# Cached attention inside the output projection's program, and the own tokens' convolution inside the own projections

### Which function is being tuned?

```python
# B: short convolution, then SiLU, over q, k and v (CONV_W = 4 taps)
xc = jnp.concatenate([conv_prefix.astype(qkv.dtype), qkv], axis=1)
conv_new = xc[:, xc.shape[1] - (CONV_W - 1):]
conv = sum(xcf[:, tap:tap + l] * cw[tap] for tap in range(CONV_W))
conv = jax.nn.silu(conv)
...
# A, new tokens: keys and values of the cache and the new rows
k_all = jnp.concatenate([k_cache.astype(F32), kf], axis=1)
v_all = jnp.concatenate([v_cache.astype(F32), vf], axis=1)
for win, dil in A_PATTERNS:
    parts.append(_dilated_gather(qf, k_all, v_all, slopes, dil, win // dil, buf))
...
y = jnp.concatenate([y_a, y_b, y_c, y_d], axis=-1) @ w_out[layer]
x = x + y
out = _rms(x, final_norm_w).astype(dt)
```

### What was edited?

The convolution moves out of the own mixers. VectorE now does it for q, k and v behind its share of the own projections, into buffers that are free by then; for that, the rows of the last group from before the own tokens are projected first, and TensorE and ScalarE do the halo and the last rows in the midst of the projections. The first part of the own mixers is put in a new order: the SiLU of q and k comes early, and the pooling's product, the exponential of k of the C branch, the copy of its transposed k and the gates' tanh come later. `attend_cache` now only hands its buffers on, and its work is done inside `finish`, between the first merges; the tile of new tokens goes last instead of first, and takes the cache's output from SBUF instead of DRAM. The diff, cut to its core:

```diff
+def own_convolved(io):
+    qk = io["work"][3][:, 0:4 * OWN].rearrange("p (n t) -> p n t", n=4)
+    v = io["work"][1][:, 2 * OWN:4 * OWN].rearrange("p (n t) -> p n t", n=2)
+    return [qk[:, n, :] for n in range(4)] + [v[:, n, :] for n in range(2)]
...
                            (*range(1, NT + 1), *QUERIES) if kind == "att" else range(1, NT + 1))]
-        units = [u for g in range(len(groups)) for u in [v for v in units if v[0] == g] + [(g, None)]]
+        last = len(groups) - 1
+        units = [u for g in range(len(groups)) for u in
+                 [(g, None)] * (g == last) + [v for v in units if v[0] == g] + [(g, None)] * (g < last)]
         ends = {g: max(n for n, u in enumerate(units) if u[0] == g) + 1 for g in range(len(groups))}
         TILE_ORDER = (1, 2, 3, 4, 0)
+        HALO_AFTER = ends[2]
         turn_of = {tile: n for n, tile in enumerate(TILE_ORDER)}
         att_units = [n for n, (g, tile) in enumerate(units) if groups[g][0] == "att" and tile is not None and tile > 0]
...
                 fetch_half_group(nc.sync, io, n)
-            by_tile = lambda name: io[name].rearrange("(t p) n -> p t n", p=P)
-            sp.dma_start(own_fm[:, FM_KV:FM_CQ, :], io["own_kv"]).then_inc(early, 16)
-            sp.dma_start(own_rows[:, :, 0:F_W], by_tile("own_z")).then_inc(early, 16)
-            sp.dma_start(own_rows[:, :, R_CI:R_CI + BW], by_tile("own_i")).then_inc(early, 16)
+                if n == 3:
+                    sp.dma_start(own_fm[:, FM_KV:FM_CQ, :], io["own_kv"]).then_inc(early, 16)
+                    sp.dma_start(own_rows[:, :, 0:F_W], by_tile("own_z")).then_inc(early, 16)
+                    sp.dma_start(own_rows[:, :, R_CI:R_CI + BW], by_tile("own_i")).then_inc(early, 16)
             ahead(sp)
...
+            def last_channels():
+                wait_taken(pe, units.index((1, None)))
+                pe.wait_ge(dve_taken, sum(by_dve(n) for n in range(len(units))))
+                pe.wait_ge(early, 48)
+                pe.wait_ge(loads, 32)
+                for n in range(FM_KV):
+                    cols = slice(OWN_GROUP + n * P, OWN_GROUP + (n + 1) * P)
+                    last = nc.tensor.transpose(halo_bank[:, n * EXTRA:(n + 1) * EXTRA], extra[:, cols], ident[0:EXTRA, 0:EXTRA])
+                last.then_inc(halo_ps, 1)
+                for n in range(3 * BW // P):
+                    last = nc.tensor.transpose(last_bank[n // 4][0:CONV - 1, n % 4 * P:(n % 4 + 1) * P],
+                                               own_fm[:, n, OWN:OWN + FM_LEAD], ident[:, :])
+                last.then_inc(halo_ps, 1)
             for n in range(len(units)):
                 project(n)
...
+                if n == HALO_AFTER:
+                    last_channels()
...
+            constants, out, taken = io["own_constants"], own_convolved(io), 0
+            convw = constants.convw
+            dve.wait_ge(constants.loads, 16 * constants.n_loads)
+            nc.vector.tensor_scalar(convw[:, :, :], convw[:, :, :], 0.5, None, ALU.mult).then_inc(taps_ready, 1)
+            dve.wait_ge(taps_ready, 1)
+            dve.wait_ge(early, 48)
+            for blocks in ((2, 3, 4, 5), (0, 1)):
+                if 0 in blocks:
+                    dve.wait_ge(dve_taken, sum(by_dve(n) for n in range(len(units))))
+                    dve.wait_ge(halo_taken, 1)
+                for tap in range(CONV):
+                    if tap:
+                        dve.wait_ge(convolved, taken)
+                    for n in blocks:
+                        src, wk = own_fm[:, n, tap:tap + OWN], convw[:, n, tap:tap + 1]
+                        ins = (nc.vector.scalar_tensor_tensor(out[n], src, wk, out[n], ALU.mult, ALU.add) if tap else
+                               nc.vector.tensor_scalar(out[n], src, wk, None, ALU.mult))
+                        ins.then_inc(convolved, 1)
+                        taken += 1
...
-        cv, kvc = sb("cv", [P, 6, OWN]), sb("kvc", [P, 6, OWN])
-        squares = cv[:, 0:4, :]
+        squares, kvc = sb("squares", [P, 4, OWN]), sb("kvc", [P, 6, OWN])
+        cv_qk = io["work"][3][:, 0:4 * OWN].rearrange("p (n t) -> p n t", n=4)
+        cv_v = io["work"][1][:, 2 * OWN:4 * OWN].rearrange("p (n t) -> p n t", n=2)
         gates, lns = sb("gates", [P, 2, OWN_UNITS]), sb("lns", [P, 2, OWN_UNITS])
...
             need(pe, "pT_ready", NT)
-            for t in range(NT):
-                for g in range(4):
-                    to = t % 2 * BW + g * D
-                    last = mm(T[:, 2 + t // 2, to:to + D], pT[:, t, g * P:(g + 1) * P], poolw[:, g, :], start=True, stop=True)
-            done(last, "poolw_ps")
-            need(pe, "kt_ready")
-            for pair in range(2):
-                for t in range(NT):
-                    last = nc.tensor.transpose(T[:, pair, t * P:(t + 1) * P], kt[:, t, pair * P:(pair + 1) * P], ident[:, :])
-            done(last, "kcT_ps")
-            need(pe, "gates_ready", 2)
-            need(pe, "gsel_ready")
-            need(pe, "G_ready")
-            mm(gc_ps, tri, gates[:, 0, :], start=True, stop=True)
-            mm(gl_ps, same, gates[:, 0, :], start=True, stop=True)
-            done(mm(egl_ps, ones[:, :], gsel[:, :, :].rearrange("p u c -> p (u c)"), start=True, stop=True), "sums_ps")
             need(pe, "silu_qk")
-            need(pe, "kcT_ready")
-            need(pe, "yD_ready")
...
+            need(pe, "gates_ready", 2)
+            need(pe, "gsel_ready")
+            need(pe, "G_ready")
+            mm(gc_ps, tri, gates[:, 0, :], start=True, stop=True)
+            mm(gl_ps, same, gates[:, 0, :], start=True, stop=True)
+            done(mm(egl_ps, ones[:, :], gsel[:, :, :].rearrange("p u c -> p (u c)"), start=True, stop=True), "sums_ps")
+            need(pe, "squares_ready", 1)
+            need(pe, "kt_ready")
+            for t in range(NT):
+                for pair in range(2):
+                    last = nc.tensor.transpose(T[:, t, (2 + pair) * P:(3 + pair) * P], kt[:, t, pair * P:(pair + 1) * P], ident[:, :])
+            done(last, "kcT_ps")
             def gram(n, first):
...
+            need(pe, "kcT_ready")
+            for t in range(NT):
+                for g in range(4):
+                    to = BW + g * D
+                    last = mm(T[:, t, to:to + D], pT[:, t, g * P:(g + 1) * P], poolw[:, g, :], start=True, stop=True)
+            done(last, "poolw_ps")
             need(pe, "silu_v")
+            need(pe, "yD_ready")
             for t in range(NT):
...
-            need(act, "lk_ready")
-            done(do(kt[:, :, :], kt[:, :, :], ACT.Exp), "kt_ready")
+            done(do(kvc[:, 0:4, :], cv_qk, ACT.Tanh), "tanh_qk")
             for n, t in enumerate(POOL_ORDER):
                 need(act, "pool_ps", n + 1)
                 done(do(pT[:, t, :], T[0:D, t, :], ACT.Copy), "pT_ready")
             need(act, "G_ps")
             done(do(G[:, :, :], K[:, :, :], ACT.Copy), "G_ready")
             done(do(qcT[:, :, :], fm[:, 6:8, FM_LEAD:], ACT.Tanh, scale=0.5), "qc_tanh")
-            for n, col in enumerate((R_GB, R_CG, R_DG)):
-                if n == 1:
-                    need(act, "kcT_ps")
-                    done(do(kcT[:, :, :], T[:, 0:2, :], ACT.Copy), "kcT_ready")
-                done(do(sg[:, :, n * BW:(n + 1) * BW], rows[:, :, col:col + BW], ACT.Tanh, scale=0.5), "gate_tanh")
-            need(act, "poolw_ps")
-            done(do(rows[:, :, R_DX:R_DX + BW], by_tile(T[:, 2:4, :]), ACT.Copy), "yD_ready")
-            need(act, "conv_qk", 4 * CONV)
-            done(do(kvc[:, 0:4, :], cv[:, 0:4, :], ACT.Tanh), "tanh_qk")
-            need(act, "conv_v", 2 * CONV - 1)
-            done(do(kvc[:, 4:6, :], cv[:, 4:6, :], ACT.Tanh), "tanh_v")
+            done(do(kvc[:, 4:6, :], cv_v, ACT.Tanh), "tanh_v")
             nc.scalar.preload_act_table_set("natural_log_exp_and_others")
+            need(act, "lk_ready")
+            done(do(kt[:, :, :], kt[:, :, :], ACT.Exp), "kt_ready")
             by_row = lambda n: squares[:, 2 * n:2 * n + 2, :].rearrange("p a t -> p (a t)").rearrange("p (t n) -> p t n", t=NT)
             need(act, "keys_ps")
...
+            need(act, "kcT_ps")
+            done(do(kcT[:, :, :].rearrange("p a (t n) -> p t a n", t=NT),
+                    T[:, :, BW:].rearrange("p t (a n) -> p t a n", a=2), ACT.Copy), "kcT_ready")
             c_decay(0)
             need(act, "lengths_ready", 1)
...
                 done(do(decay[:, :, :], decay[:, :, :], ACT.Exp), "decay_ready")
+            need(act, "poolw_ps")
+            act.wait_ge(io["stored"]["raw_rows"], 16)
+            done(do(rows[:, :, R_DX:R_DX + BW], T[:, :, BW:], ACT.Copy), "yD_ready")
             c_decay(1)
...
+                if k == 2:
+                    for n, col in enumerate((R_GB, R_CG, R_DG)):
+                        done(do(sg[:, :, n * BW:(n + 1) * BW], rows[:, :, col:col + BW], ACT.Tanh, scale=0.5), "gate_tanh")
+                    nc.scalar.preload_act_table_set("natural_log_exp_and_others")
```

(229 more changed lines are left out.)

251 lines of the change are left out of this document (34 added, 217 removed).

### What does the profiler show before the change?

The page is one execution under the profiler, slowest core; times in us unless marked ns, Lnnn a source line. Parts: engine busy times, 40 slices in busy tenths (PEclk is TensorE's granted clock), DMA queues, the critical chain, the costliest instruction groups (busy, mean ns, idle before and its releaser), DMA issues. The chain is left out here.

```text
span 1409.9 us, 45999 instructions; the slowest of 8 cores (1397.9 to 1409.9 us)
## 1 busy us (share of the span) xinstructions
PE 1200.5 (85%) x20753; PEld 1041.9 (74%) x20753; DVE 615.8 (44%) x1357; ACT 477.4 (34%) x994; POOL 301.7 (21%) x301
## 2 busy tenths in 40 slices
PE   3789899999999999999999997999655683696397
PEld 3679889889999999999999995676535562473165
DVE  3754455345345354354353213310785234461363
ACT  4643433442433333333333203221441103262342
POOL 0143034124133131231241000100632021012200
PEclk9899999899999999999999999999765555595699
DMA  8402111111201202102102144430000016174231
GB/s 225 150 33 62 33 60 35 61 33 33 77 18 62 62 19 77 47 33 77 48 33 65 36 131 104 138 120 2 7 3 6 4 48 165 63 238 124 74 112 60
DMA packets 74721, 97.80 MB, mean 69 GB/s; under 512 B 11079, under 2 KB 62549, under 8 KB 74390
## 3 DMA queue, kind: packets, MB, share of 16 engines
q1 hardware_dynamic: 71008, 89.46, 21.9%
q0 software_dynamic: 2208, 5.03, 1.0%
q10 hardware_dynamic: 1310, 0.37, 0.1%
HBM read 79.91 MB, written 15.49 MB: 68 GB/s over the span
## 5 line engine op out<-in xcount | busy, mean ns | idle before, releaser
L1496 PE MATMUL p_pj<-p_w_high,p_x_high 128*128 128x264 f32 (+3 forms) x704 | 221.6, 315 | 1.4 <-DVE p_w_low L1893 1.4
L1496 PE MATMUL p_pj<-p_x_high,p_w_high 128*128 128x256 f32 x672 | 202.2, 301 | 22.8 <-DVE p_w_low L1893 22.3
L1496 PE MATMUL p_pj<-p_w_low,p_x_high 128*128 128x264 f32 (+3 forms) x704 | 204.6, 291 | 0.1
L1496 PE MATMUL p_pj<-p_w_high,p_x_low 128*128 128x264 f32 (+3 forms) x704 | 204.3, 290 | 0.0
L1496 PE MATMUL p_pj<-p_x_high,p_w_low 128*128 128x256 f32 x672 | 190.4, 283 | 0.0
L1496 PE MATMUL p_pj<-p_x_low,p_w_high 128*128 128x256 f32 x672 | 190.1, 283 | 0.0
L1496 PEld LDWEIGHTS p_pj<-p_x_high,p_w_high 128*128 128x128 f32 x672 | 128.2, 191 | 26.3 <-issue 22.5
L1496 PEld LDWEIGHTS p_pj<-p_w_high,p_x_high 128*128 128x128 f32 (+1 forms) x704 | 133.4, 189 | 10.5 <-DVE p_w_low L1893 0.9
L1496 PEld LDWEIGHTS p_pj<-p_w_low,p_x_high 128*128 128x128 f32 (+1 forms) x704 | 133.8, 190 | 3.3
L1496 PEld LDWEIGHTS p_pj<-p_w_high,p_x_low 128*128 128x128 f32 (+1 forms) x704 | 133.9, 190 | 3.0 <-issue 0.2
L1496 PEld LDWEIGHTS p_pj<-p_x_low,p_w_high 128*128 128x128 f32 x672 | 128.5, 191 | 0.6
(11 more groups left out here) (577 smaller groups left out, 2443.1 us busy)
## 6 DMA issues: line engine op xcount, KB each, us to landing
p_x_raw<-in_x_fm SPq DMA_DIRECT2D x32, 512.0 KB, 7.2
p_x_rows<-in_x_rows SPq DMA_DIRECT2D x16, 1024.0 KB
work<-in_w_in SPq DMA_DIRECT2D x8, 1024.0 KB, 10.7
work<-in_w_in SPq DMA_DIRECT2D x12, 512.0 KB, 6.9
att_rows<-p_rows SPq DMA_DIRECT2D x20, 256.0 KB, 4.0
wo<-in_w_out SPq DMA_DIRECT2D x4, 1024.0 KB
c_kT<-att_rows SPq DMA_DIRECT2D x10, 256.0 KB, 6.7
work<-in_x_fm SPq DMA_DIRECT2D x2, 1024.0 KB, 12.6
```

The source lines that it names most:

```text
L1496: last = mm(out, lhs[a], rhs[b], start=start and n == 0, stop=stop and n == 2)
```

### How long did it take before?

| | before |
|---|---|
| median of 3 runs (us) | 1414.57 (1410.94 to 1483.92) |
| profiled execution: time / span of its slowest core (us) | 1411.68 / 1409.9 |
| PE busy in the span | 1200.5 us (85%) |
| DVE / ACT / POOL busy | 615.8 (44%) / 477.4 (34%) / 301.7 us (21%) |
| mean granted TensorE clock of core 3 | 0.883 |

### What was predicted before the run?

Where the change acts, VectorE and the two ends of programs were taken to set the pace, not TensorE. 16 + 3 - 3 + 4 = 20 us off 1414.6 gave 1394 us, range 1379 to 1408 us.

### Did it help?

Run time went down by 0.98%.

The kernel after takes 1397.91 us (median of 4 runs, 1397.41 to 1402.33) against 1415.95 us for the kernel before (median of 4, 1410.94 to 1483.92). One run of before, the one of 1483.92 us, was in a second, slower state and 5% above the fastest; such runs are left out of all ratios, and the ratio is then 0.9902, with a 95% interval of 0.9874 to 0.993. That is 13.9 us less, 9.9 to 17.8. The medians without that run, 1397.9 and 1414.6 us, lie 16.7 us apart, inside the same interval. The profiled execution took 1397.54 us, its slowest core 1395.7 us, the other cores 1378.4 to 1392.7 us.

What follows compares the result with a forecast made beforehand.

Steps and rivals of the forecast that it cites:

- the largest term: Start of the own mixers, up to the first reduction: some 16 us gained of 19.0 us of VectorE convolution.
- 16 of the 19 us are gained in the head: Own mixers before the first reduction: q and k's convolution leaves VectorE; decays, one activation and transposes then lead; 16 us gained.
- The gate activations give back 3 us: Own mixers' solve: gate activations put between two of its levels cost about 3 us.
- 3 us at the boundary: Projection program's tail before the mixers' first instruction: shrinks by 3 us with the halo work pulled ahead.
- A start of the projections 4 us earlier in the last program: Merged last program: loads, first merges and w_out's splitting overlap the cache's chain; first projection some 4 us earlier.
- The way in which the time was to end on the other side: Mixers and merged program: gates' table loads and cache's waits each cost over 10 us; about 1445 us, slower chance 0.04.

### Why was the prediction right, and where its steps missed?

The prediction said 1394 us, 1379 to 1408, within 2%. Measured were 1397.9 us, 13.9 us less than before where 20 us had been summed. The range and the verdict held; the reasons held in part, and that the largest term fitted is luck. The times of stages below are medians over the eight cores of a profiled execution. "Before" and "after" are the two kernels.

**The main cause.** The gain is made at the start of the own mixers, ahead of the first row-norm reduction, by two edits of which each needs the other: the convolution moves under the projections, where VectorE was idle for 56 us, and the tanh and SiLU of q and k move to the front of ScalarE's and VectorE's queues. With both, the first reduction comes 20.9 us after the mixers' start instead of 37.3, and the mixers take 164.5 us instead of 178.8. With the convolution moved and the old order of the queues, the first reduction came after 36.2 us, the mixers took 176.3 us, and the kernel took 2.5 us less than before (0.8 more to 5.8 less). With the new order but the convolution left in the mixers, these were 38.3 and 182.8 us, and the kernel was 6.0 us slower than before. Two chains of equal length stood in front of the tanh in before, 29.9 us after the mixers' start: VectorE's convolution, and ScalarE's own queue, which reached the tanh after 28.8 us in the median core even with the convolution gone. How long the second is goes with TensorE's granted clock: on the three of the eight cores where it returned to full speed early, the tanh came after 23.2 to 25.5 us and the convolution's leaving was by itself worth 4.5 to 6.8 us up to the reduction, not 1.1.

**"16 of the 19 us are gained in the head."** The number was nearly right, 16.4 us to the first reduction. The step behind it was wrong: the prediction gave the gain to the 19.0 us of convolution that leave VectorE, and named decays, an activation and transposes as what then leads. They do come right ahead of the reduction in after, but only with the new order. With the convolution gone and the old order kept, ScalarE's queue led, and the reduction came 1.1 us sooner. The prediction counted the new order only as a cost.

**"The gate activations give back 3 us."** A cost of this size is there, but elsewhere. From the first reduction to the triangular solve the mixers took 18.8 us before and 23.7 after, 4.9 us more; with the old order put back it was 18.5 us, and with the new order but the convolution left in the mixers 23.1 us, so it comes with the order. On core 3 the trace shows a new wait of 5.90 us of VectorE there, behind the pooling's product of 4.22 us and ScalarE's copy of it. The prediction did not look at the product's late place; no run moved that product alone. The gates' tanh with its two table loads cost nothing that shows: from the solve's start to the mixers' end three kernels with them in that place took 119.9, 119.9 and 123.8 us, against 122.7 before. On core 3 of after, ScalarE was idle for 10.94 us ahead of the copy in front of them and still idle for 4.16 us ahead of the next one.

**"3 us at the boundary."** This was right in size: from the last scaling of a projected tile by ScalarE (its start) to the mixers' first instruction the time was 7.1 us before and 4.2 us after, the same on all eight cores to 0.1 us. The mixers start at 989.3 us in the median core of after and at 991.9 us in that of before, 2.7 us sooner, while the cores of one execution differ by 8.0 us in before and 9.6 us in after.

**"A start of the projections 4 us earlier in the last program."** This missed: the median went from 41.1 to 41.6 us and the whole program from 107.3 to 106.8. The overlap is there, but the product with the cache's values, which stands ahead of the first projection, now starts 35.1 us after the program's start instead of 18.0. VectorE is asked for more ahead of the probabilities that it needs: two merges of the attention's parts, as the prediction said, and its half of w_out's low parts (w_out less its rounded copy), 4.63 us, which before ran under that product and now stands in front of it. With the probabilities copied ahead of the low parts the projection started 3.4 us sooner and the program took 102.7 us. A second delay was not tested by itself: the first three small VectorE instructions on the attention's parts took 0.72, 2.27 and 2.28 us while GpSimd was at its half of the low parts (9.28 us), where the same three took 0.16 to 0.17 us each in before.

What the merge alone did to the kernel was 1.7 us less, with an interval that takes in zero.

The sum in place of the forecast one, by the stages' medians: 16.4 up to the first reduction, less 4.9 from there to the solve, plus 2.8 behind it, plus 2.9 at the boundary, plus 0.5 in the last program, less 1.2 in the two programs between, is 16.5 us; the timed runs say 13.9, 9.9 to 17.8. The 2.8, the 0.5 and the 1.2 are within what executions with the same instructions differ by.

The way in which the time was to end on the other side, the gates and the cache's waits each costing over 10 us, did not happen. The nearest to it is the run with the convolution left in the mixers, which shows how the new order turns bad: an instruction put early in a queue holds up all behind it when its input is late. Its tanh waited 21.01 us for the convolution.

### What carries over to other kernels?

Before work is moved off a busy engine, ask what else its consumer stands behind: here the consumer's own in-order queue was as long as the producer's, and neither edit paid much without the other (2.5 us less with the move alone and 6.0 us more with the order alone, against 13.9 us less together). When instructions are put in a new order around a gain, look for what the moved ones now stand in front of. This forecast missed two: w_out's low parts, which a run with them moved back sized at 4.1 us of the last program, and the pooling's product, behind which the trace shows VectorE's new wait in a stretch that became 4.9 us longer, though no run moved it alone. Look at the granted clock of a stage too: the same start of the mixers took 19.3 to 24.8 us up to the reduction, by when TensorE's clock came back. Compare stages over all cores by their medians when the kernels' times spread as much as the terms that are to be sized.

### What did the runs show of the hardware?

GpSimd's elementwise work stretched VectorE's, and the stretched time is recorded as busy time. Four multiplications of 128x512 by a per-partition scalar took 7.06 us beside GpSimd's convolution of v and 1.68 us in the projections of after without it; one instruction on 128x1056 took 2.94 against 1.26 us, and one on 128x4 went from 0.16 to 2.27 us. A reduction of 32x1288 was not stretched: 1.48 us beside GpSimd's subtractions in before and 1.48 us without them in after. Taking GpSimd's part away and giving VectorE half as much again made VectorE's total shorter, 16.3 instead of 19.0 us. The Trainium skill, page "SBUF — State Buffer", section on who interferes with whom, says that the two engines share a port pair as an exclusive lock, that in the two-port modes the later one "fully blocks", and that a VectorE instruction with two SBUF inputs contends with a GpSimd instruction that reads SBUF. The trace agrees: four GpSimd instructions in 9.28 us are 2.32 us each, and the two small VectorE instructions beside them took 2.27 and 2.28 us, as if each waited for one of them.

TensorE's granted clock was at half of full speed when the own mixers started, behind an idle stretch of TensorE of 7.1 us (core 3; 8.3 us in before), and the cores of one execution got it back at different times. With the convolution moved and the old order, core 7 had 1.00 from 8 us after the mixers' start on, while core 3 had 0.50 up to 17 us although its TensorE was busy in all of it but the first 3 us; their first reductions came after 30.5 and 36.5 us. What sets the moment is open.

The time from the last program's start to its first projection spread from 39.9 to 44.4 us over the cores of before, and up to 46.3 us where the first prompt tile's parts were waited for 6.80 us (the run with v's convolution on VectorE). In the merged program, where these loads are issued while the cache's keys are still being turned, it lay between 41.5 and 42.6 us in after. How much of that reaches the slowest core's time was not settled.
